# A decoder step: the input taken by column blocks instead of by token blocks

### What is the reference?

```python
def rmsnorm(x, w):
    xf = x.astype(jnp.float32)
    y = xf * lax.rsqrt(jnp.mean(xf * xf, axis=-1, keepdims=True) + EPS)
    return (y * w.astype(jnp.float32)).astype(x.dtype)

gbp, gcp, up_, qp, kp, vp = split_mix(rmsnorm(xp, norm_mix_w[l]) @ w_in[l])   # prompt, (512, 1024) @ (1024, 3072)
gbs, gcs, us, qs, kn, vn = split_mix(rmsnorm(xs, norm_mix_w[l]) @ w_in[l])    # samples
...   # conv mixer, differential attention over prompt and paged keys
xp = xp + jnp.concatenate([yconv_p, yattn_p], axis=-1) @ w_out[l]
...   # cross-attention over memory, then
xp = xp + conv_ffn(rmsnorm(xp, norm_ffn_w[l]), ...)
y_prompt = rmsnorm(xp, norm_final_w)
```

### Which lines change?

x is loaded by four pairs of column blocks: each DMA brings 256 channels of all 512 tokens. The first two weight tiles are loaded between them, behind the first and the second pair. Each block k is transposed into one bank (S0, S1, T0, T1 in turn), copied to x by one engine (even k VectorE, odd k ScalarE), split by `apply` and squared; the first query tile takes each block as a `part`, and from k = 4 on the second tile takes two parts a step. The samples are transposed by a step of their own. The identity is loaded by the SP queue, and the packed vectors (norm weights and others) by ScalarE's. Waits that guarded the old buffers name the new steps.

```diff
-    s += [("x_in", i) for i in range(4)]
-    s += [("first_split", 0), ("x_in", 4), ("setup",)]
-    s += [("apply", "in", k) for k in range(KT)]
-    s.append(("first_split", 1))
-    s += [("squares", k, "x") for k in range(KT)]
+    first, second = TILE["in", "q", 0], TILE["in", "q", 1]
+    s += [("x_in", 0), ("setup",), ("x_in", 1), ("x_samples",)]
+    for k in range(KT):
+        s.append(("apply", "in", k))
+        if k == 0:
+            s.append(("first_split", 0))
+        if k + 2 < KT:
+            s.append(("x_in", k + 2))
+        if k < KT - 1:
+            s.append(("part", first, k))
+        if k == 3:
+            s.append(("first_split", 1))
+        if k >= 4:
+            s += [("part", second, j) for j in (2 * k - 8, 2 * k - 7) if j < 6]
+        s.append(("squares", k, "x"))
     tile("in", "q", 0)
-    s += [("half_tile", TILE["in", "q", 1]), ("norm", "in")]
+    s += [("part", second, 6), ("norm", "in")]
     tile("in", "q", 1)
     s += [("setup_2",), ("bias",)]
...
+PARTS = {n: sum(step[:2] == ("part", n) for step in SCHEDULE) for n in range(len(TILES))}
...
+        if kind == "x_in":
+            uses = [use(("S0", "S1", "T0", "T1")[step[1] % 4])]
...
                         if n == 2 * GB:
-                            sp.wait_ge(free["T1"], use_of["x_in", 4][1][1] + 1)
-                            sp.wait_ge(free["T0"], use_of["x_in", 4][0][1] + 1)
+                            for k in range(4, KT):
+                                wait_taken(sp, *use_of["x_in", k][0])
...
-            for i in range(4):
-                sp.dma_start(x_tok[:, i, :], xp[:, i, :]).then_inc(sem(f"x_loaded{i}"), 16)
-            sp.dma_start(x_tok_s[0:32, :], t["x_sample"].rearrange("b q c -> (b q) c")).then_inc(sem("x_loaded4"), 16)
...
+            sp.dma_start(ident[:, :], t["const_ident"]).then_inc(sem("ident_loaded"), 16)
+            for j in range(4):
+
+                cols = slice(2 * j * P, (2 * j + 2) * P)
+                sp.dma_start(x_tok[:, :, cols], xp[:, :, cols]).then_inc(sem(f"x_loaded{j}"), 16)
+                if j == 0:
+                    sp.dma_start(x_tok_s[0:32, :], t["x_sample"].rearrange("b q c -> (b q) c")
+                                 ).then_inc(sem("x_loaded4"), 16)
+                    load_weights(0)
+                if j == 1:
+                    load_weights(1)
             sp.dma_start(page_ids[:, :], t["page_table"].rearrange("(o b) n -> o (b n)", o=1)).then_inc(sem("ids_loaded"), 16)
-            for n in range(4):
+            for n in range(2, 4):
                 load_weights(n)
...
                 elif kind == "x_in":
                     pe.wait_ge(sem("ident_loaded"), 16)
-                    pe.wait_ge(sem(f"x_loaded{arg}"), 16)
-                    src = x_tok[:, arg, :] if arg < 4 else x_tok_s[0:32, :]
-                    for j in range(2):
-                        turn(uses[j], [(src[:, (4 * j + d) * P:(4 * j + d + 1) * P], d * P) for d in range(4)])
+                    pe.wait_ge(sem(f"x_loaded{arg // 2}"), 16)
+                    turn(uses[0], [(x_tok[:, i, arg * P:(arg + 1) * P], i * P) for i in range(4)])
+                elif kind == "x_samples":
+                    pe.wait_ge(sem("x_loaded4"), 16)
+                    turn(uses[0], [(x_tok_s[0:32, k * P:(k + 1) * P], 32 * k) for k in range(KT)])
...
+                elif kind == "part":
+                    tile(arg, latest, step[2], step[2] + 1)
...
-            act.dma_start(ident[:, :], t["const_ident"]).then_inc(sem("ident_loaded"), 16)
+            for row, name, n in ((V_MIX, "norm_mix_w", KT), (V_CROSS, "norm_cross_w", KT),
+                                 (V_MEM, "norm_mem_w", KT), (V_FFN, "norm_ffn_w", KT)):
+                act.dma_start(packed[row:row + n, 0, :], t[name][0].rearrange("(k p) -> k p", p=P)
+                               ).then_inc(sem("packed_loaded"), 16)
...
-                elif kind == "x_in":
+                elif kind == "x_in" and arg % 2:
                     wait_full(act, uses[0])
...
+                    act.activation(prompt(x[:, arg, :]), by_half(bank[uses[0][0]]), ACT.Copy).then_inc(free[uses[0][0]], 1)
...
-                        if arg == "in" and k == 0:
-                            wait_taken(act, *use_of["x_in", 4][0])
-                            wait_taken(act, *use_of["x_in", 4][1])
+                        if arg == "in":
+                            wait_taken(act, *use_of["x_in", k][0])
+                            wait_taken(act, *use_of["x_samples",][0])
                             wait_taken(act, *use_of["setup",][0])
...
-                elif kind == "x_in":
-                    wait_full(dve, uses[1])
...
+                elif kind == "x_in" and arg % 2 == 0:
+                    wait_full(dve, uses[0])
+                    dve.tensor_copy(prompt(x[:, arg, :]), by_half(bank[uses[0][0]])).then_inc(free[uses[0][0]], 1)
+                elif kind == "x_samples":
+                    wait_full(dve, uses[0])
+                    dve.tensor_copy(x[:, :, HALF_P:HALF + HALF_S],
+                                    bank[uses[0][0]][:, 0:KT * 32].rearrange("p (k s) -> p k s", s=32)
+                                    ).then_inc(free[uses[0][0]], 1)
```

More of the change, by code:

```diff
@@ L914, in _, with tile @@
         def _(pe):
-            def tile(n, latest, first_half):
+            def tile(n, latest, k0, k1):
                 w = TILES[n]
                 hi, lo = split[w["phase"]]
-                middle = w["kt"] // 2 if n in HALVED else 0
                 pe.wait_ge(w_lo_ready, n + 1)
@@ L923, in tile @@
                 halves = 2 if w["phase"] != "mem" else 1
-                for k in range(middle) if first_half else range(middle, w["kt"]):
+                for k in range(k0, k1):
                     if w["first"]:
@@ L944, in tile @@
                                            stop=(k == w["kt"] - 1 and a == 2))
-                if not first_half:
+                if k1 == w["kt"]:
                     mm.then_inc(tile_done, 1)
@@ L994, in _ @@
                               start=True, stop=True).then_inc(full["S0"], 1)
+                elif kind == "part":
+                    tile(arg, latest, step[2], step[2] + 1)
                 elif kind in ("tile", "half_tile"):
-                    tile(arg, latest, kind == "half_tile")
+                    kt = TILES[arg]["kt"]
+                    begun = kt // 2 if arg in HALVED else PARTS[arg]
+                    tile(arg, latest, *((0, begun) if kind == "half_tile" else (begun, kt)))
                 elif kind in ("k_out", "v_out"):
@@ L1233, in rstd_of @@
                 return act.activation(out, out, ACT.Exp, scale=-0.5)
-            act.dma_start(ident[:, :], t["const_ident"]).then_inc(sem("ident_loaded"), 16)
+            for row, name, n in ((V_MIX, "norm_mix_w", KT), (V_CROSS, "norm_cross_w", KT),
+                                 (V_MEM, "norm_mem_w", KT), (V_FFN, "norm_ffn_w", KT)):
+                act.dma_start(packed[row:row + n, 0, :], t[name][0].rearrange("(k p) -> k p", p=P)
+                               ).then_inc(sem("packed_loaded"), 16)
+            act.dma_start(packed[V_FINAL:V_FINAL + KT, 0, :], t["norm_final_w"].rearrange("(k p) -> k p", p=P)
+                           ).then_inc(sem("packed_loaded"), 16)
+            act.dma_start(packed[V_CW:V_CW + 3 * CT, 0, :], t["conv_mix_w"][0].rearrange("w (k p) -> (w k) p", p=P)
+                           ).then_inc(sem("packed_loaded"), 16)
+            act.dma_start(packed[V_CB:V_CB + CT, 0, :], t["conv_mix_b"][0].rearrange("(k p) -> k p", p=P)
+                           ).then_inc(sem("packed_loaded"), 16)
+            act.dma_start(packed[V_SUB:V_SUB + 1, 0, :], t["subln_w"]).then_inc(sem("packed_loaded"), 16)
             act.preload_act_table_set("natural_log_exp_and_others")
@@ L1268, in _ @@
                     if q // KT == norms.index("in"):
-                        wait_taken(act, *use_of["x_in", 4][0])
-                        wait_taken(act, *use_of["x_in", 4][1])
+                        wait_taken(act, *use_of["x_in", step[1]][0])
+                        wait_taken(act, *use_of["x_samples",][0])
                     elif step[2] == "mem":
```

### Where does the old version spend its time?

How to read it: one execution, slowest core, us unless ns; L and a number is a source line. 1 busy time by engine, 2 the same in 40 slices (tenths; PEclk the granted TensorE clock), 3 DMA queues, 4 the chain that set the end, 5 groups by cost and what they waited for, 6 DMA issues and landing times.

```text
span 1033.0 us, 19196 instructions
## 1 busy us (share of the span) xinstructions
PE 967.5 (94%) x7675; PEld 884.1 (86%) x7675; DVE 560.5 (54%) x1021; ACT 361.8 (35%) x670; POOL 97.9 (9%) x213
## 2 busy tenths in 40 slices
PE   5999999978988999999889999999999999999996
PEld 4977766747878999988656999999999999999995
DVE  4544523626677645335433448777347783477643
ACT  4422212223445436234323334343124331234332
POOL 2220000000000012000000002221012220122000
PEclk8999998998999999999999999999999999999998
DMA  8656678841111246624652422233233232323213
GB/s 236 206 175 212 202 240 284 276 158 42 42 41 42 84 123 196 214 81 155 233 205 101 97 82 83 82 98 88 82 91 94 82 88 85 94 85 95 72 37 103
DMA packets 162491, 131.36 MB, mean 127 GB/s; under 512 B 5819, under 2 KB 139222, under 8 KB 162370
## 3 DMA queue, kind: packets, MB, share of 16 engines
q1 hardware_dynamic: 159940, 124.40, 39.0%
q0 software_dynamic: 2320, 5.68, 1.9%
q10 hardware_dynamic: 144, 0.07, 0.0%
HBM read 123.12 MB, written 7.00 MB: 126 GB/s over the span
## 4 chain that ended last, share of the span: by engine, by line
PE 81%; DVE 7%; issue 4%; ACT 3%; SPq 2%; DMA 2%; DVEq 0%; ACTq 0%
PE proj L942 66%; PE T L954 7%; PE score L1031 2%; PE score L1147 1%; PE score L1132 1%; PE score L1059 1%; SPq L665 1%; DVE score L1790 1%; ACT pages L1392 1%; DMA w_raw<-in_w_in 1%; SPq L682 1%; PE score L1165 1%; ACT w_hi L1227 1%; DVE a_lo L1593 1%; DVE norm_area L1587 0%
## 5 line engine op out<-in xcount | busy, mean ns | idle before, releaser
L942 PE MATMUL proj<-a_hi,w_hi 128*128 128x272 f32 (+1 forms) x992 | 222.7, 296 | 4.2 <-DVE a_lo L1593 2.6
L942 PE MATMUL proj<-a_hi,w_lo 128*128 128x272 f32 (+1 forms) x992 | 216.5, 289 | 0.0
L942 PE MATMUL proj<-a_lo,w_hi 128*128 128x272 f32 (+1 forms) x992 | 216.4, 289 | 0.0
L1527 DVE TENSOR_TENSOR w_lo<-w_raw,w_hi 128x1024 fp32r<-128x1024 f32 (+1 forms) x132 | 159.0, 1205 | 62.5 <-ACT w_hi L1227 62.2
L1227 ACT ACTIVATE w_hi<-w_raw 128x1024 fp32r<-128x1024 f32 (+1 forms) x132 | 137.2, 1039 | 159.3 <-PE proj L942 143.0
L942 PEld LDWEIGHTS proj<-a_hi,w_hi 128*128 128x128 f32 x992 | 162.0, 191 | 15.2 <-issue 12.5
L942 PEld LDWEIGHTS proj<-a_lo,w_hi 128*128 128x128 f32 x992 | 162.4, 191 | 0.1
L942 PEld LDWEIGHTS proj<-a_hi,w_lo 128*128 128x128 f32 x992 | 160.9, 191 | 0.0
L942 PE MATMUL proj<-d_hi,w_hi 128*128 128x272 f32 x704 | 145.4, 288 | 0.0
L942 PE MATMUL proj<-d_hi,w_lo 128*128 128x272 f32 x704 | 144.8, 288 | 0.0
L942 PE MATMUL proj<-d_lo,w_hi 128*128 128x272 f32 x704 | 144.6, 287 | 0.0
(11 more groups left out here) (257 smaller groups left out, 1219.3 us busy)
## 6 DMA issues: line engine op xcount, KB each, us to landing
w_raw<-in_w_up SPq DMA_DIRECT2D x44, 512.0 KB, 3.8
w_raw<-in_w_in SPq DMA_DIRECT2D x24, 512.0 KB, 5.0
pages<-in_cache_k SPq DMA_DIRECT2D x40, 256.0 KB, 4.4
early_pages<-in_cache_v SPq DMA_DIRECT2D x40, 256.0 KB, 4.5
w_raw<-in_w_ckv SPq DMA_DIRECT2D x16, 512.0 KB, 3.9
c_pages<-in_cache_mem_k SPq DMA_DIRECT2D x16, 512.0 KB, 6.6
c_pages<-in_cache_mem_v SPq DMA_DIRECT2D x16, 512.0 KB, 5.2
w_raw<-in_w_down SPq DMA_DIRECT2D x16, 448.0 KB, 3.7
```

Of the source, the lines that this page charges most:

```text
L942: mm = pe.matmul(proj[n % 2][:, half, 0:width], wt, act[:, k, half * HALF:half * HALF + width], start=(k == 0 and a == 0), stop=(k == w["k ...
L1527: dve.tensor_tensor(w_lo[:, n % W_RING, 0:kt, :], w_raw[:, n % W_RING, 0:kt, :], w_hi[:, n % W_HI_RING, 0:kt, :].bitcast(F32), ALU.subtrac ...
```

### How fast was the old version?

| | us |
|---|---|
| median of three runs | 1035.6 (1034.36 to 1038.36) |
| the profiled execution's own time | 1035.47 |
| its span in the profile | 1033.0 |
| TensorE matmuls busy | 967.5 (94% of the span) |
| VectorE busy | 560.5 (54%) |
| ScalarE busy | 361.8 (35%) |
| DMA, mean over the span | 127 GB/s |

### What was expected?

The order of the work bounds the start, TensorE's chain nearly all the rest. Norm at 27.5 us, 4.2 us earlier, plus 1.4 us behind it: 5.6 us in all, so 1030.0 us, range 1026.0 to 1035.0.

### Did it help?

New time over old: 1.0032, so close to no change.

The changed kernel takes 1039.0 us (median of 19 runs, 1035.26 to 1043.63), the kernel before in the same runs 1035.32 us. The ratio is 1.0032, 95% interval 1.0017 to 1.0046: slower by about 3.3 us, where 5.6 us less were forecast. The ratio is estimated over all these runs and is not the quotient of the two medians, which lie 3.7 us apart. The profiled execution took 1039.94 us, its span is 1038.1 us.

What follows compares the result with a forecast made beforehand.

Steps and rivals of the forecast that it cites:

- What bounds the start: At the start the order of the work is the limit, not TensorE; nearly all that follows is TensorE's own chain.
- VectorE's sum without its waits: From the first a_hi on, VectorE owes about 17 us of work, so 25.5 us if it never waits.
- the first a_hi at 8.5 us: Block 0's a_hi estimated at 8.5 us: first copy out of PSUM at 6.72 us, vector setup before it.
- TensorE's eleven parts: Eleven parts of six matmuls behind the fourth block, 0.76 us each, bring TensorE close to VectorE's time.
- what is left behind the norm: One part of the second tile left instead of four: third tile about 4 us behind the norm, not 5.4; 1.4 us gained.
- The step from the norm to the end: Behind the norm nearly all is TensorE's own chain, so a norm 4.2 us earlier moves the end by as much.
- The slower case that was named: Late pieces, blocks waiting in program order, clock at 0.50: norm 2 us later, kernel 1038 us; chance of slower 0.09.

### Why was the prediction wrong?

**What bounds the start: right, but not to the end.** The forecast said that the start is limited by the order of the work and not by TensorE. The loss lies in that order: in the changed kernel ScalarE waited 9.7 us for transposes of x, 8.9 us of them in the loop over the blocks. In a second execution it was 8.2 us, 7.4 of them in the loop.

**The step that failed: VectorE's sum without its waits.** The forecast added up what VectorE owes from the first a_hi on, 17 us, and set aside 2 us more for the hand-overs between the engines and for TensorE. Measured are 23.2 us, from 12.71 us to the end of the last add at 35.89: 14.9 us of work and 8.3 us in which VectorE waited. The work was even 2.1 us less than forecast. (An add was priced at 0.81 us from a row that holds short waits as well, and the first of the eight is a plain copy; an add took 0.72 us.) The waits that were left out are with TensorE: block k+2 is transposed only behind the parts of the blocks before, a part waits for VectorE's a_lo, ScalarE's copy of an odd block stands ahead of the next square and a_hi, and a_lo waits for a_hi. The three engines form a ring. This is the main cause of the slower time. With the parts taken out of the loop, and all else of the change kept, the last add ended at 28.40 us, the third query tile, the first whole tile behind the norm, started at 37.02 us instead of 41.06 (39.22 in a second execution), and the ratio to before was 0.9993 (0.9981 to 1.0005), clear of the changed kernel's 1.0032 (1.0017 to 1.0046). With the parts kept and only each transpose one block further ahead, ScalarE's waits in the loop fell from 8.9 to 3.5 us and the third tile started at 37.71 us. The Trainium skill, page "TensorE: Matmul & The Clock Gate", section "Architectural detail: the array is 16× 32×32, not 1× 128×128", says that ScalarE and VectorE take their instructions strictly in order. The trace agrees: the square of block 5, whose x was there at 23.14 us, ran at 31.82 us, behind the copy of block 7.

**A step mis-sized: the first a_hi at 8.5 us.** It came at 12.71 us, 4.2 us later. The forecast gave no price to the landing of the packed vectors. The first pair of blocks let TensorE start at 6.19 us (4.75 us before), and the last packed vector landed at 9.73 us, with TensorE standing behind it for 2.5 us. With the setup, the step that transposes these vectors, moved behind the first blocks, the first a_hi came at 10.66 us and the third tile at 37.49 us, 1.73 us earlier than in the execution of the changed kernel at the same clock. The norm's matmul came at 37.92 us and not at 27.5, 10.4 us late: 4.2 us for the late a_hi, 8.3 us of waits and 2.0 us in which TensorE ended its parts behind the last add, less the 2.1 us of work that VectorE did not have and the 2 us that had been set aside. But the late start alone makes no loss: the run without parts had it too (12.85 us), and before the change the first a_hi came at 17.86 us.

**Right: TensorE's eleven parts. Mis-sized: what is left behind the norm.** The forecast put eleven parts of 0.76 us behind the fourth block. With the transposes one block further ahead and the setup moved behind, these took 8.52 us without a gap, from 25.53 us on, and so they, not VectorE, set the third tile at 37.03 us, where it stood before the change (37.15). Behind the norm's matmul the third tile now starts after 3.14 us, 5.41 before: 2.3 us gained, where 1.4 were forecast. Three parts fewer at the forecast's own 0.76 us make 2.3.

**The step from the norm to the end failed in one direction.** The forecast took an earlier norm to move the end by as much. A later one did move what follows: in the changed kernel the third tile started 3.91 us later than before and the first scores of the paged keys 3.95 us later. An earlier one did not. With the transposes further ahead, the setup behind the first blocks and the second tile's weights and parts earlier as well, the third tile started at 35.76 us, 1.39 us before that of the kernel before, but the first scores of the paged keys only 0.19 us earlier (58.95 against 59.14 us). There TensorE waits 0.67 us for q_rows from GpSimd, behind a trip of the bias table to memory and back. That trip began 0.78 us later than before the change, and its write took 5.6 us to land in that execution; GpSimd's next step came 1.9 to 5.9 us behind the start of the write in the eight traces, so the size of this wait is of one execution. The ratio was 1.0 (0.9984 to 1.0017), too wide to show 1.4 us either way.

**The slower case that was named** came near in the time (1038 us against 1039.0), in part by luck. It put the norm 2 us later than before; it came 6.2 us later (4.3 in the second execution), and the shorter way behind the norm gave 2.3 us back. Its cause holds in part: blocks wait in program order, but mostly for transposes behind matmuls. Data of x that come late cost 1.4 us at the first pair, and a low clock cost 1.5 us in one of the two executions and nothing in the other.

**What stays open.** The start gives 3.9 us in one execution of the changed kernel and 2.1 us in the other; the comparisons gave 0.32% and 0.25%, that is 3.3 and 2.6 us. Behind the third tile the executions differ by their clock as well. In both traces of the changed kernel a projection near 600 us took 2.8 us more at a low clock, and in none of the six traces of other kernels. So how much of the slower time is the start's and how much that projection's is not shown. Over all its executions the changed kernel's clock was not lower: the median of the mean granted clock is 0.982 in the comparison, and 0.981 in the runs without parts. The intervals of the single edits (transposes ahead 0.9983 to 1.0024, setup behind 0.9985 to 1.0026) overlap with that of the changed kernel. For these the third tile's start is shown, the time is not.

### What carries over to other kernels?

When blocks are streamed through several in-order engines, follow one block through the whole ring of engines: a step that feeds the next block (here a transpose) must stand in every queue ahead of the work that consumes the earlier ones. Before a start is made shorter, look for the work that has no slack behind it: here eleven parts on TensorE held the third tile at 37.03 us, 0.1 us below the old start, and the q_rows behind a bias table on its way through memory had been ready only 2.0 us ahead of their use in the old kernel (57.14 and 59.14 us).

### What did the runs show of the hardware?

The eight packed vectors are small (28.5 KB by the sizes of their loads) and went on ScalarE's own queue from 0.75 us on, yet the last, issued at 3.55 us, took 6.18 us to land, while the transfers of x and the first weights ran. The Trainium skill, page "DMA: Bandwidth & Descriptors", section "Issuing engines are not separate DMA queues", says that transfers started by different engines run on the same DMA engines and interleave; this case fits that, with 5.87 to 6.35 us for that load, of 0.5 KB, in the five executions where the chain shows it.

The granted clock of a row doesn't tell the pace of the first matmuls. In the changed kernel the first part's six matmuls took 1.73 us at 15.72 us, while the clock of 14 to 18 us is given as 1.00; later parts take 0.76 us.

In both profiled executions of the changed kernel a projection near 600 us took 20.9 us for its 144 matmuls instead of 18.18, with a granted clock of 0.66 at 600 to 610 us, right behind 44 narrow transposes (16 columns each). The transposes themselves took 3.12 us there, and 2.84 us in the other traces. The kernel before shows 18.18 us for the projection, and so do the five kernels of the other experiments. No run shows whether this belongs to the change, and it is left open.
